# Memory's keys and values as three rounded products, with the low parts of their weights made on GpSimd

## The chip, the cores and the metric

The kernel runs on one core of a Trainium2 chip. The core has a matrix engine (TensorE, PE), a vector engine (VectorE, DVE), a scalar engine (ScalarE, ACT), GpSimd (POOL) and a queue for DMAs (SyncE, SP). Each works through its own instructions in order and waits for the others at semaphores. The metric is the device time of one execution in microseconds (us), as the median of several runs.

## The reference, cut to what matters

The program computes two decoder blocks of one sequence of 512 positions and width 1024. The first block has two layers. Each layer mixes (latent attention with 8 heads beside a causal depthwise convolution of 31 taps over 512 channels), then attends to a memory of 256 rows, then runs a feed-forward part. The second block (attention, retention, 64 experts) is not touched by the change.

```python
def memory_cross_attention(x, mem, w_q, w_kv, w_o):
    B, S, D = x.shape
    M = mem.shape[1]
    q = (x @ w_q).reshape(B, S, XA_HEADS, XA_HEAD_DIM)
    kv = (mem @ w_kv).reshape(B, M, 2, XA_HEADS, XA_HEAD_DIM)
    k, v = kv[:, :, 0], kv[:, :, 1]
    s = jnp.einsum('bshd,bmhd->bhsm', q, k).astype(jnp.float32) * (XA_HEAD_DIM ** -0.5)
    p = jax.nn.softmax(s, axis=-1).astype(v.dtype)
    o = jnp.einsum('bhsm,bmhd->bshd', p, v).reshape(B, S, D)
    return o @ w_o
```

The change concerns `mem @ w_kv`: 256 rows by 1024, times 1024 by 2048, once in each of the two layers. `mem` is the same in both.

## The kernel before

**Two kinds of product.** Most dense products of the program are made of three rounded ones. A float32 matrix is split into a high part (its rounding to the type float32r) and a low part (the float32 value less the high part, rounded too), and `product` issues high x high, high x low and low x high for each block of 128 rows. A product whose operands are not given as pairs is issued once, as plain float32; in the profile each such instruction has two records. Memory's keys and values were of this plain kind.

**Weights come in pieces.** A piece is 128 partitions by up to 2048 numbers (a megabyte) and lies in one of three slots (`piece0` to `piece2`). `pieces` lists them all in the order of use, with a flag that says whether a piece is split. Of a split piece ACT writes the high part into one of three other slots (`split_high`, `piece_high`), and DVE overwrites the piece by its low part (`split_low`). Both are issued one piece ahead: when an engine comes to piece n, it splits piece n+1 (`next_piece`). The memory pieces are not split; there are eight per layer, four of values and four of keys. PE waits for a piece with `piece_ready`.

**The order in a layer's mixer** is written out by hand, engine by engine (`mixer_pe`, `mixer_act`, `mixer_dve`, `mixer_pool`). First come the input projections. In layer 0 the memory is then turned: PE transposes it into four PSUM banks and ACT copies them to `memT`, [128, 8, 256]. Then follow the up projections and 32 attention steps, four for each head, n = 4h + i. In step n:

- PE makes the scores of step n, then four k-blocks of memory's values (n below 16, `half_values_pe`) or keys (from 16 on, `half_keys_pe`), transposes the probabilities of step n-2 and multiplies those of step n-3 with the values.
- DVE adds the mask and takes the maximum, scales it, takes the reciprocal of the sum of step n-1 and issues four convolution taps (`convolve`: gate_acc = hT * weight + gate_acc). The taps last until step 26. In steps 28 to 31 PE turns the convolution's result, and DVE normalises it.
- ACT makes the exponential of step n, scales step n-1 and copies PE's results out of PSUM.
- GpSimd has little to do: a few powers for the norms, the copies of the turned key (`key_turned_pool`) and one multiplication of the turned queries for each group of four heads (`turn_pool`, tile `turn_raw`).

One piece serves four steps. The PSUM banks are handed out in turn (`Banks`): whoever takes one waits until its last reader is done with it.

Of the kernel before, what the change touches and what calls it, by code (L numbers as in the profile page):

```python
# [13 lines left out]
ACT = mybir.ActivationFunctionType  # L14
AX = mybir.AxisListType

P = 128
# [176 lines left out]
class Net:  # L194
# [18 lines left out]
    def at(self, *mark):  # L213
        return self.marks.get(mark, (None, 0)) if self.counting else self.marks[mark]
# [30 lines left out]
    def carve_from(self, offset):  # L245
        self.taken = offset
# [19 lines left out]
    def memory(self):  # L266
# [2 lines left out]
        self.psum = [self.ctx.enter_context(nc.psum_tensor(f"bank{i}", [P, BANK], F32)) for i in range(8)]  # L269
        self.x_tok = self.sb("x_tok", [P, NT, D])  # L270
        memory_at = (nc.sbuf_base + 31) // 32 * 32
        self.memT = self.sb("memT", [P, KD, MEM])
        self.norm_room = self.sb("norm_room", [P, 2 * D])
        self.ident = self.sb("ident", [P, P])
        self.swap_q = self.sb("swap_q", [P, P])
# [19 lines left out]
        carve, carve_from = self.carve, self.carve_from  # L295
        carve_from(XT_LOW_AT)
        self.xT_low = carve("xT_low", KD, S, twin=True)

        carve_from(8 * 256)
        self.angle = carve("angle", S)  # L300
# [190 lines left out]
    def pieces(self):  # L491
# [11 lines left out]
        for layer in range(DEPTH):  # L503
            w = a["mix_w_in"][layer]
            by_rows("latents", w, 0, KD, 0, BANK)
            for c0 in range(0, CONV, 2 * P):
                by_columns("conv gate", w, U0 + CONV + c0, U0 + CONV + c0 + 2 * P)
                by_columns("conv in", w, U0 + c0, U0 + c0 + 2 * P)
            by_columns("memory values", a["xa_w_kv"][layer], D, 2 * D, wants_split=False)
            by_columns("memory keys", a["xa_w_kv"][layer], 0, D, wants_split=False)  # L510
            for half in range(2):
                by_rows("mix out", a["mix_w_o"][layer], 0, KD, half * BANK, (half + 1) * BANK)
            by_columns("cross query", a["xa_w_q"][layer], 0, D)
            for half in range(2):
                by_rows("cross out", a["xa_w_o"][layer], 0, KD, half * BANK, (half + 1) * BANK)
            for f0, f1 in ((0, FH), (FH, FT)):
                for f in range(f0, f1, 2):
                    c0, c1 = f * P, min(f + 2, f1) * P
                    by_columns("ffn gate", a["ffn_w_in"][layer], c0, c1)
                    by_columns("ffn up", a["ffn_w_in"][layer], FFN + c0, FFN + c1)  # L520
                for half in range(2):
                    by_rows("ffn down", a["ffn_w_down"][layer], f0, f1, half * BANK, (half + 1) * BANK)
# [91 lines left out]
        self.next_piece(e, label, self.split_high)  # L614

    def dve_piece(self, e, label):
        self.next_piece(e, label, self.split_low)

    def pe_piece(self, e, label):
        n = e.cursor  # L620
# [509 lines left out]
    def half_keys_pe(self, e, layer, u):  # L1130

        c, k0 = u // 2, u % 2 * (KD // 2)
        if u % 4 == 0:
            self.keys_piece = self.pe_piece(e, "memory keys")
        n = self.keys_piece
        if u % 2 == 0:
            self.banks.take(e, "mem_k", layer, c)
        e.wait_ge(*self.piece_ready(n))
        for m in range(MT):
            e.wait_ge(*self.at("memT", m, 4))  # L1140
        cols = self.piece_cols(n, c % 2 * P, P)
        self.product(e, self.bank("mem_k", layer, c)[:, 0:MEM], lambda k: cols(k0 + k), lambda k: self.memT[:, k0 + k, :],
                     KD // 2, first=(k0 == 0), last=(k0 > 0)).then_inc(*e.tick("pe", "mem_k", layer, c, k0))
        if k0:
            self.banks.give(("mem_k", layer, c), "mem_k", layer, c)
        if u % 4 == 3:
            self.release(e, n)

    def half_values_pe(self, e, layer, u):
# [8 lines left out]
        for b in (0, 4):  # L1158
            e.wait_ge(*self.at("memT", m, b))
        cols = self.piece_cols(n, 0, 2 * P)  # L1160
        self.product(e, self.bank("mem_v", layer, q, m)[:, 0:2 * P],
                     lambda k: self.memT[:, k0 + k, m * P:(m + 1) * P], lambda k: cols(k0 + k), KD // 2,
                     first=(k0 == 0), last=(k0 > 0)).then_inc(*e.tick("pe", "mem_v", layer, q, m, k0))
        if k0:
            self.banks.give(("mem_v", layer, q, m), "mem_v", layer, q, m)
# [28 lines left out]
    def mixer_act(self, e, layer):  # L1194
# [28 lines left out]
        if l == 0:  # L1223
            for m in range(MT):
                for b in (0, 4):
                    e.wait_ge(*at("pe", "memT", m, b))
                    e.activation(self.memT[:, b:b + 4, m * P:(m + 1) * P],
                                 self.bank("memT", m, b)[:, :].rearrange("p (j c) -> p j c", j=4), ACT.Copy).then_inc(
                        *e.tick("memT", m, b))
        for k in range(4):  # L1230
            e.wait_ge(*at("pe", "cT", l, k))
            e.activation(self.cT[:, k, :], self.bank("cT", l, k)[:, :], ACT.Copy, scale=self.col(l, PC_QN + k)).then_inc(
# [49 lines left out]
    def mixer_dve(self, e, layer):  # L1282
# [43 lines left out]
        e.tensor_tensor(kr, kr, self.cos_q[NOPE:QKD, :], ALU.mult).then_inc(*e.tick("kr_cos", l))  # L1326
        e.wait_ge(*e.own())
        e.tensor_tensor(kr, kr, turned, ALU.add).then_inc(*e.tick("kr_rotated", l))
        steps = [(h, i) for h in range(HEADS) for i in range(NT)]
        for n in range(len(steps) + 4):  # L1330
            if n < len(steps):
# [61 lines left out]
    def mixer_pool(self, e, layer):  # L1393
        l = layer
        e.begin(f"mixer{layer}")
        for i in range(NT):
            self.root_pool(e, i, 2, "c", l, i)
        if l:
            e.wait_ge(*self.at(*self.work_free(l)))
        e.wait_ge(*e.own())  # L1400
        e.memset(self.hT[:, :, 0:PAD], 0.0).then_inc(*e.tick("padded", l))
        for j in range(2):
            self.key_turned_pool(e, l, j)
        for g in range(2):
            self.turn_pool(e, l, g)

# [1869 lines left out]
```

## Time and profile before

| | us |
|---|---|
| median of 3 runs | 3255.35 (3254.07 to 3256.84) |
| the profiled execution's own time | 3252.44 |
| its span in the trace | 3250.6 |
| ACT busy, POOL busy | 880.6 (27%), 194.6 (6%) |
| PE's weight loads busy | 2155.0 (66%) |

The span runs from the first to the last instruction of the trace; busy time counts the instructions of an engine, not its waits. Spans of PE are modelled and overlap, so that the distance between the starts of two instructions, and not their duration, is what one costs. The mixers with their attention steps lie at about 0 to 240 us and 800 to 1020 us; the experts of the second block, which load their weights at 430 GB/s, fill the last third.

### The profile page before, as it was taken

How to read it: one execution, taken by the hardware profiler on the slowest of the kernel's cores; microseconds unless marked ns; L12 is line 12 of the kernel's file. 1: busy time of each engine (PE TensorE's matmuls, PEld its weight loads, DVE VectorE, ACT ScalarE, POOL GpSimd, SP SyncE). 2: the span in 40 equal slices, each digit the busy share in tenths (PEclk: the TensorE clock that was granted, in tenths of full speed). 3: DMA queues.
4: the chain of work that ended last, by engine and by line, in shares of the span. 5: the costliest groups of instructions: out<-in, count | busy, mean ns of one | idle time of the engine just before them, and what ended most of it. 6: DMA issues, size and time to landing. Idle time of an engine off the chain costs nothing.

```text
span 3250.6 us, 34881 instructions
## 1 busy us (share of the span) xinstructions
PE 3082.0 (95%) x14749; PEld 2155.0 (66%) x14749; DVE 1389.2 (43%) x2295; ACT 880.6 (27%) x1408; POOL 194.6 (6%) x182
## 2 busy tenths in 40 slices
PE   9999999999999999999999999999999999999995
PEld 7678688887667778888888787887443434344332
DVE  5675553335486553333767665534311111111112
ACT  3452322222244222222244442322111111111111
POOL 0000000000000000000211010000100000000000
PEclk9999999999999999999999999999999999999998
DMA  5122122333222212323222221224999999999997
GB/s 180 52 78 91 65 91 90 100 112 115 65 65 91 78 65 97 98 97 117 85 85 69 67 92 59 67 96 183 377 429 430 430 430 430 430 429 430 430 429 295
DMA packets 191955, 611.05 MB, mean 188 GB/s; under 512 B 13380, under 2 KB 130916, under 8 KB 166960
## 3 DMA queue, kind: packets, MB, share of 16 engines
q1 hardware_dynamic: 177296, 585.65, 46.2%
q10 hardware_dynamic: 9056, 18.83, 1.7%
q0 software_dynamic: 5440, 4.27, 0.4%
q8 instruction: 118, 1.93, 0.2%
q14 instruction: 45, 0.37, 0.0%
HBM read 600.30 MB, written 18.90 MB: 190 GB/s over the span
## 4 chain that ended last, share of the span: by engine, by line
PE 79%; DVE 11%; DMA 3%; ACT 3%; issue 2%; POOL 1%; ACTq 0%; SPq 0%; POOLq 0%; DVEq 0%
PE bank L123 76%; PE bank L126 3%; DVE gate_acc L141 2%; DMA highs<-in_moe_w 2%; DVE x_tok L141 2%; POOL root L138 1%; DVE piece_rounded L138 1%; DVE stat L156 1%; ACT piece_high_rounded L129 1%; DVE probs L144 1%; DVE aprobs L144 1%; ACT probs L129 1%; DVE qs L138 1%; DVE xT_low_rounded L138 0%; DVE small L135 0%
## 5 line engine op out<-in xcount | busy, mean ns | idle before, releaser
L138 DVE TENSOR_TENSOR piece_rounded<-piece,piece_high_rounded 128x2048 fp32r<-128x2048 f32 (+2 forms) x160 | 346.7, 2171 | 528.7 <-ACT piece_high_rounded L129 528.6
L123 PE MATMUL bank<-xT_rounded,piece_high_rounded 128*128 128x512 f32 (+1 forms) x1424 | 541.0, 380 | 11.9 <-DVE xT_low_rounded L138 7.1
L123 PE MATMUL bank<-xT_low_rounded,piece_high_rounded 128*128 128x512 f32 (+1 forms) x1424 | 538.2, 378 | 0.0
L123 PE MATMUL bank<-xT_rounded,piece_rounded 128*128 128x512 f32 (+1 forms) x1424 | 537.9, 378 | 0.0
L138 DVE TENSOR_TENSOR gate_and_hidden<-gate_and_hidden,bank 64x512 f32<-64x512 f32 x64 | 69.2, 1081 | 759.6 <-ACT gate_and_hidden L129 759.5
L129 ACT ACTIVATE piece_high_rounded<-piece 128x2048 fp32r<-128x2048 f32 (+2 forms) x160 | 288.1, 1804 | 254.5 <-DMA piece<-in_ffn_w_down 101.9
L123 PEld LDWEIGHTS bank<-xT_rounded,piece_high_rounded 128*128 128x128 f32 x1424 | 268.9, 189 | 64.0 <-DVE xT_low_rounded L138 8.1
L123 PEld LDWEIGHTS bank<-xT_rounded,piece_rounded 128*128 128x128 f32 x1424 | 268.9, 189 | 49.7
L123 PEld LDWEIGHTS bank<-xT_low_rounded,piece_high_rounded 128*128 128x128 f32 x1424 | 269.0, 189 | 48.3
L123 PE MATMUL bank<-xT,xeT 128*64 128x512 f32 x496 | 240.5, 642 | 54.5 <-issue 54.1
L123 PE MATMUL bank<-tail_pair,xeT 128*64 128x512 f32 x512 | 248.2, 642 | 0.9 <-DVE g L138 0.9
L123 PE MATMUL bank<-piece_high,xeT 128*64 128x512 f32 x512 | 226.1, 594 | 1.9 <-DMA highs<-in_moe_w 1.7
L123 PE MATMUL bank<-highs,xeT 128*64 128x512 f32 x496 | 219.4, 595 | 0.0
L123 PEld LDWEIGHTS bank<-xT,xeT 128*64 128x64 f32 x496 | 70.4, 147 | 188.0 <-issue 187.7
L129 ACT ACTIVATE gate_and_hidden<-bank 64x512 f32<-64x512 f32 x64 | 37.8, 591 | 484.2 <-PE bank L123 484.2
L141 DVE SCALAR_TENSOR_TENSOR gate_acc<-hT,cols,gate_acc 128x512 f32<-128x512 f32 x240 | 163.3, 744 | 0.0
L123 PEld LDWEIGHTS bank<-piece_high,xeT 128*64 128x64 f32 x512 | 67.6, 137 | 131.7 <-issue 131.7
L138 POOL TENSOR_TENSOR root<-root,power 128x1 f32<-128x1 f32 (+2 forms) x60 | 61.0, 1017 | 1456.7 <-DVE root L135 1456.7
L123 PE MATMUL bank<-piece_high_rounded,hidT_rounded 128*128 128x512 f32 x352 | 137.2, 390 | 0.0
L123 PE MATMUL bank<-piece_high_rounded,hidT_low_rounded 128*128 128x512 f32 x352 | 137.0, 389 | 0.0
L123 PE MATMUL bank<-piece_rounded,hidT_rounded 128*128 128x512 f32 x352 | 136.9, 389 | 0.0
L123 PE MATMUL bank<-piece_high_rounded,xT_rounded 128*128 128x512 f32 (+1 forms) x320 | 120.7, 377 | 5.2 <-DVE xT_low_rounded L138 2.7
(340 smaller groups left out, 4825.1 us busy)
## 6 DMA issues: line engine op xcount, KB each, us to landing
tail_pair<-in_moe_w SPq DMA_DIRECT2D x32, 2048.0 KB, 21.6
piece_high<-in_moe_w SPq DMA_DIRECT2D x32, 2048.0 KB, 17.2
highs<-in_moe_w SPq DMA_DIRECT2D x32, 2048.0 KB, 21.7
xT<-in_moe_w SPq DMA_DIRECT2D x31, 2048.0 KB, 17.4
mT_pair<-in_moe_w SPq DMA_DIRECT2D x22, 2048.0 KB, 22.7
pieces<-in_moe_w SPq DMA_DIRECT2D x22, 2048.0 KB, 22.4
memory_norms<-in_moe_w SPq DMA_DIRECT2D x21, 2048.0 KB, 22.6
piece<-in_ffn_w_in SPq DMA_DIRECT2D x40, 1024.0 KB, 4.9
```

The costliest lines, as they stand in the source:

```text
L123: return self.engine.matmul(*a, **k) if self.engine is not None else Nothing()
L126: return self.engine.transpose(*a, **k) if self.engine is not None else Nothing()
L129: return self.engine.activation(*a, **k) if self.engine is not None else Nothing()
L138: return self.engine.tensor_tensor(*a, **k) if self.engine is not None else Nothing()
L141: return self.engine.scalar_tensor_tensor(*a, **k) if self.engine is not None else Nothing()
L144: return self.engine.tensor_tensor_reduce(*a, **k) if self.engine is not None else Nothing()
L156: return self.engine.bn_stats(*a, **k) if self.engine is not None else Nothing()
```

## The change

- The memory pieces are split like the others. ACT makes their high parts in its usual places, one piece ahead.
- Their low parts are not made by DVE (`dve_split` leaves them out) but by GpSimd, with the same subtraction (`memory_splits_pool`).
- The turned memory is split once, in layer 0: ACT writes its high part into `memT`, DVE its low part into a new tile `memT_low`, and the four PSUM banks come free only after that.
- Both products get pairs as operands and so are issued as three rounded products for each block.

```diff
-        self.memT = self.sb("memT", [P, KD, MEM])
+        self.memT = self.sb_twin("memT", [P, KD, MEM])
...
-            by_columns("memory values", a["xa_w_kv"][layer], D, 2 * D, wants_split=False)
-            by_columns("memory keys", a["xa_w_kv"][layer], 0, D, wants_split=False)
+            by_columns("memory values", a["xa_w_kv"][layer], D, 2 * D)
+            by_columns("memory keys", a["xa_w_kv"][layer], 0, D)
...
     def dve_piece(self, e, label):
-        self.next_piece(e, label, self.split_low)
+        self.next_piece(e, label, self.dve_split)
+
+    def dve_split(self, e, n):
+        if not self.plan[n][0].startswith("memory"):
+            self.split_low(e, n)
+
+    def memory_splits_pool(self, e, layer, first, last):
+
+        starts = [n for n, (label, _, _) in enumerate(self.plan[:self.dense]) if label.startswith("memory")]
+        for n in starts[layer * 8 + first:layer * 8 + last]:
+            self.split_low(e, n)
...
-        self.product(e, self.bank("mem_k", layer, c)[:, 0:MEM], lambda k: cols(k0 + k), lambda k: self.memT[:, k0 + k, :],
+        self.product(e, self.bank("mem_k", layer, c)[:, 0:MEM], lambda k: cols(k0 + k),
+                     lambda k: (self.memT[:, k0 + k, :], self.memT_low[:, k0 + k, :]),
                      KD // 2, first=(k0 == 0), last=(k0 > 0)).then_inc(*e.tick("pe", "mem_k", layer, c, k0))
...
-                     lambda k: self.memT[:, k0 + k, m * P:(m + 1) * P], lambda k: cols(k0 + k), KD // 2,
+                     lambda k: tuple(x[:, k0 + k, m * P:(m + 1) * P] for x in (self.memT, self.memT_low)),
+                     lambda k: cols(k0 + k), KD // 2,
...
-                    e.activation(self.memT[:, b:b + 4, m * P:(m + 1) * P],
-                                 self.bank("memT", m, b)[:, :].rearrange("p (j c) -> p j c", j=4), ACT.Copy).then_inc(
-                        *e.tick("memT", m, b))
+                    self.high_of(e, self.memT[:, b:b + 4, m * P:(m + 1) * P],
+                                 self.bank("memT", m, b)[:, :].rearrange("p (j c) -> p j c", j=4)).then_inc(
+                        *e.tick("memT_high", m, b))
...
+        if l == 0:
+            for m in range(MT):
+                for b in (0, 4):
+                    at_ = (slice(None), slice(b, b + 4), slice(m * P, (m + 1) * P))
+                    e.wait_ge(*at("memT_high", m, b))
+                    self.low_of(e, self.memT_low[at_], self.bank("memT", m, b)[:, :].rearrange("p (j c) -> p j c", j=4),
+                                self.memT[at_]).then_inc(*e.tick("memT", m, b))
...
+        self.memory_splits_pool(e, l, 0, 1)
         for j in range(2):
             self.key_turned_pool(e, l, j)
-        for g in range(2):
-            self.turn_pool(e, l, g)
+        self.turn_pool(e, l, 0)
+        self.memory_splits_pool(e, l, 1, 4)
+        self.turn_pool(e, l, 1)
+        self.memory_splits_pool(e, l, 4, 8)
```

On GpSimd, in layer 0's mixer, this stood in a row before (the keys' copies, then the two multiplications of the turned queries, then the norms' powers):

```order
L162 MEMSET hT 128x4x30
L132 COPY heads_k_81<-k_ropeT 32x512
L132 COPY heads_k_82<-k_ropeT 32x512
L138 TENSOR_TENSOR turn_raw<-turn_raw,cos_q 128x512 x2
L138 TENSOR_TENSOR root<-root,power 128x1 x16
```

and this stands there now:

```order
L162 MEMSET hT 128x4x30
L138 TENSOR_TENSOR piece_rounded<-piece,piece_high_rounded 128x2048
L132 COPY heads_k_84<-k_ropeT 32x512
L132 COPY heads_k_85<-k_ropeT 32x512
L138 TENSOR_TENSOR turn_raw<-turn_raw,cos_q 128x512
L138 TENSOR_TENSOR piece_rounded<-piece,piece_high_rounded 128x2048 x3
L138 TENSOR_TENSOR turn_raw<-turn_raw,cos_q 128x512
L138 TENSOR_TENSOR piece_rounded<-piece,piece_high_rounded 128x2048 x4
L138 TENSOR_TENSOR root<-root,power 128x1 x16
```

Eight subtractions of 128x2048 have come in: one ahead of the keys' copies, three between the two multiplications, four behind the second.

On ACT, in the first two attention steps (`probs` are the probabilities, `heads_q` and `heads_k` the next head's queries and keys), before:

```order
L129 ACTIVATE probs_85,small<-probs_85,small 128x128
L129 ACTIVATE heads_q_80<-bank 64x512
L129 ACTIVATE heads_k_82<-bank 64x512
L129 ACTIVATE probs_86,small<-probs_86,small 128x256
L129 ACTIVATE probs_85<-probs_85,small 128x128
```

and now:

```order
L129 ACTIVATE probs_88,small<-probs_88,small 128x128
L129 ACTIVATE piece_high_rounded<-piece 128x2048
L129 ACTIVATE heads_q_83<-bank 64x512
L129 ACTIVATE heads_k_85<-bank 64x512
L129 ACTIVATE probs_89,small<-probs_89,small 128x256
L129 ACTIVATE probs_88<-probs_88,small 128x128
```

A high part has come in at the end of step 0, ahead of the exponential of step 1; the same comes every fourth step. On DVE the attention steps are unchanged; the four low parts of `memT` stand ahead of them.

## Rows read from the trace of the kernel before

**Rows 1.** The page, sections 1 and 4: busy time and the chain's shares

```profile
PE 3082.0 (95%) x14749; PEld 2155.0 (66%) x14749; DVE 1389.2 (43%) x2295; ACT 880.6 (27%) x1408; POOL 194.6 (6%) x182
...
PE 79%; DVE 11%; DMA 3%; ACT 3%; issue 2%; POOL 1%; ACTq 0%; SPq 0%; POOLq 0%; DVEq 0%
```

**Rows 2.** Windows: length, busy PE, PEld, DVE, ACT, POOL, granted clock, DMA share

```profile
106.60:217.40 110.80, 108.90 (x504) 79.02 (x505) 97.20 (x231) 51.17 (x137) 1.27 (x1) 0.98 0.22 68
...
884.70:995.50 110.80, 108.90 (x504) 79.09 (x505) 97.28 (x232) 51.31 (x137) 1.27 (x1) 0.98 0.22 68
106.60:118.20 11.60, 11.60 (x45) 9.15 (x45) 10.62 (x25) 4.12 (x12) 0.00 (x0) 0.85 0.00 0
```

**Rows 3.** Groups of instructions, layer 0's stretch: count, busy us, mean ns

```profile
L141 DVE SCALAR_TENSOR_TENSOR gate_acc<-hT,cols,gate_acc 128x512 f32<-128x512 f32 x106 | 72.2, 743 | 0.0
```

**Rows 4.** Waits in the same stretch: us in total, times, longest

```profile
ACT probs L129 <- DVE small L135: 54.5, 28, 4.2
...
DVE c_tok_rounded L138 <- ACT yT_rounded L129: 5.3, 3, 1.8
```

**Rows 5.** Timeline of PE, one step of memory products: start, us; their group

```profile
118.55 1.89 PE L123 MATMUL bank<-piece,memT 128*128 128x256 f32 x8
...
107.17 3.31 PE L123 MATMUL bank<-piece,memT 128*128 128x256 f32 x8
...
L123 PE MATMUL bank<-memT,piece 128*128 128x256 f32 x103 | 24.4, 379 | 0.0
```

**Rows 6.** Timeline of PE, rounded products of 256 columns in the cross query

```profile
295.77 0.28 PE L123 MATMUL bank<-xT_rounded,piece_high_rounded 128*128 128x256 f32 x1
...
302.85 0.28 PE L123 MATMUL bank<-xT_rounded,piece_rounded 128*128 128x256 f32 x1
```

**Rows 7.** Groups of instructions, 100 to 240 us: costs of high and low parts

```profile
L129 ACT ACTIVATE piece_high_rounded<-piece 128x2048 fp32r<-128x2048 f32 x2 | 3.8, 1904 | 0.0
...
L138 DVE TENSOR_TENSOR c_tok_rounded<-bank,yT_rounded 128x512 fp32r<-128x512 f32 x4 | 2.8, 692 | 6.8 <-ACT yT_rounded L129 6.8
...
L138 DVE TENSOR_TENSOR piece_rounded<-piece,piece_high_rounded 128x2048 fp32r<-128x2048 f32 x1 | 2.3, 2291 | 4.0 <-ACT piece_high_rounded L129 4.0
```

**Rows 8.** Timeline ahead of the first step, layer 0

```profile
91.35 7.10 PE L123 MATMUL bank<-up_kv,cT 128*128 128x512 f32 x16 [1.50 <-ACT cT L129]
...
104.50 0.69 DVE L138 TENSOR_TENSOR turn_sin<-bank,sin_q 128x512 f32<-128x512 f32 x1 [16.13 <-PE bank L123]
```

**Rows 9.** GpSimd's operations by size: groups at 100 to 240 us, and timeline

```profile
L138 POOL TENSOR_TENSOR turn_raw<-turn_raw,cos_q 128x512 f32<-128x512 f32 x2 | 2.5, 1268 | 68.5 <-PE bank L123 68.5
...
L138 POOL TENSOR_TENSOR root<-root,power 128x1 f32<-128x1 f32 x4 | 2.2, 547 | 74.6 <-DVE root L135 74.6
...
0.73 0.10 POOL L162 MEMSET power<- 128x8 f32 x1 [0.29 <-POOLq L3270]
```

**Rows 10.** Timelines of GpSimd and DVE; durations min/median/max of one DVE group

```profile
1728.82 1.68 POOL L138 TENSOR_TENSOR raws<-raws,cos_a 128x512 f32<-128x512 f32 x1 [7.36 <-ACT raws L129]
...
1729.39 2.12 DVE L138 TENSOR_TENSOR ks<-bank,sin_a 32x512 f32<-32x512 f32 x3
...
1743.05 1.75 DVE L138 TENSOR_TENSOR piece_rounded<-piece,piece_high_rounded 128x1536 fp32r<-128x1536 f32 x1
...
1743.06 2.89 POOL L138 TENSOR_TENSOR raws<-raws,cos_a 128x512 f32<-128x512 f32 x1 [5.89 <-ACT raws L129]
...
1925.48 1.29 POOL L138 TENSOR_TENSOR raw_r<-raw_r,cos_r 128x512 f32<-128x512 f32 x1 [3.96 <-ACT raw_r L129]
...
1925.57 1.75 DVE L138 TENSOR_TENSOR qk_r<-qk_r,raw_r 128x512 f32<-128x512 f32 x1
...
L138 DVE TENSOR_TENSOR qk_r<-qk_r,raw_r x8: 693/694/1752, 1921.9 to 1957.5; 128x512 f32<-128x512 f32 x8
```

**Rows 11.** Timeline of DVE, a mask and the next tap

```profile
149.75 0.68 DVE L144 CUSTOM_DVE_ANT_0 probs<-bank,mask_q 128x512 f32<-128x512 f32 x1
...
150.62 1.40 DVE L141 SCALAR_TENSOR_TENSOR gate_acc<-hT,cols,gate_acc 128x512 f32<-128x512 f32 x2
```

More of the change, by code:

```diff
@@ L297, in memory @@
         self.xT_low = carve("xT_low", KD, S, twin=True)
+        carve_from(100 * 256)
+        self.memT_low = carve("memT_low", KD, MEM, twin=True)
         carve_from(8 * 256)
```

## The prediction

> **What bounds the kernel now.** I read the page first, then the stretches in which memory's products are made, engine by engine, then single instructions. TensorE (PE) is busy 3082.0 of 3250.6 us, and 79% of the chain that ended last is its own; VectorE (DVE) has 11% of it [rows 1]. So nearly everywhere PE time taken away is time saved. The change lies in two stretches, one per layer, in which each of 32 attention steps makes a part of the keys or values. From the first scores to the mask of step 27 it lasts 110.8 us, and layer 1 repeats layer 0 to 0.1 us in every engine's time [rows 2]. In these 110.8 us PE is busy 108.9, but DVE 97.2, ScalarE (ACT) 51.2 and GpSimd (POOL) 1.3. PE bounds, with DVE close behind: DVE has only 13.6 us idle. That distance is what the argument turns on. Most of DVE's time is the convolution, 106 taps, four per step up to step 26, 72.2 us [rows 3].
>
> **The products.** A step has four products of memory, each of two records of 256 columns. Eight records take 1.89 us, the last of them 0.38 (a record's mean is 379 ns in [rows 5]), so one starts every (1.89 - 0.38)/7 = 0.216 us and a product costs 0.432. The new product is three rounded ones of 256 columns. The trace has that shape (a 128x128 stationary operand, 256 columns) in the cross query: 60 of them start from 295.77 to 302.85 us [rows 6], one every 7.08/59 = 0.120 us, each with its own weight load. Three are 0.360. A product gets 0.072 us cheaper, a step 0.288, a layer of 32 steps 9.2: 7.8 in the first 27 steps and 1.4 in the last five. PE's need up to step 27 falls from 110.8 to 103.0.
>
> **ACT.** Seven of the eight new high parts lie in the stretch, at 1.9 us [rows 7] 13.3 us, and 51.2 becomes 64.5 of 110.8. ACT waits there 54.5 us for DVE [rows 4], which hides them. Behind each of them stands the exponential of the next step, which may go 1 us later; PE turns its result only two steps on. A high part must also wait until the piece three before has been used, but so must its own load. Cost 0; without the cover 13.
>
> **memT.** DVE makes four low parts of 128x512 from PSUM, 0.69 us each by the nearest row [rows 7], from 88.4 us on, where it is idle for 16.1 us. The four PSUM banks come free from 89.1 to 91.2; the products that take them start at 91.35, the first one first [rows 8]. Cost 0, at worst 1 us, once.
>
> **GpSimd's low parts by themselves.** A 128x512 operation with two inputs takes 1.268 us there, one with a single column 0.547, a memset of 8 columns 0.10 [rows 9]. No row has 2048 columns. From above: 4 x 1.268 = 5.07. From below, 0.547 taken as the fixed part: 0.547 + 4 x 0.721 = 3.43. With 0.10 fixed: 0.10 + 4 x 1.168 = 4.8. I take 4.8, as the 1.268 row is the same kind of operation and the 0.547 row is a power, not a subtraction. The first of a layer's eight falls before the stretch, while DVE waits for PE [rows 8]: cost 0. PE needs the next piece four steps, over 15 us, after ACT is told to make its high part; 1.9, 4.8 and 2.7 for four taps in the way make 9.4, so GpSimd should be in time. On GpSimd's own queue the turned queries (two multiplications per layer) now stand behind three splits, all done by then.
>
> **What they do to DVE.** The rows show that the two engines don't work side by side on SBUF. At 1743.06 us GpSimd started a 1.27 us operation 0.01 us after DVE had started on two SBUF tensors; it took 2.89, DVE's 1.7 and then 1.2 of its own. The other way round, at 1925.57, 0.09 after GpSimd had started, DVE's addition of two SBUF tensors took 1.75 in place of 0.69: GpSimd's rest of 1.1 first and then its own time in full. But three DVE operations with one input in PSUM took 2.12 together from 1729.39 on, as ever, with GpSimd at work until 1730.5 [rows 10]. Whoever starts first keeps the other out to the end. The taps have two SBUF inputs, hT and gate_acc. So a low part on GpSimd holds back all taps until it ends, and only what DVE does on PSUM or on single columns can pass: the mask, its scale and its reciprocal, 149.75 to the next tap at 150.62, 0.9 us [rows 11]. It takes 4.8 - 0.9 = 3.9 us from DVE, more than the 2.29 [rows 7] that DVE would need to make the low part itself.
>
> The Trainium skill, "SBUF — State Buffer", section "Who interferes with whom", states that a DVE instruction with two SBUF inputs contends with a GpSimd instruction that reads SBUF, and the later of the two is blocked until the first is over. By that rule, the trace agrees: 1.75 us in place of 0.69. The same rule speaks against this change. The skill's "GPSIMD Engine Reference", section 3.1, gives 4497 ns for an fp32 tensor_tensor of 2048 elements; an estimate by it has 3.6 us in place of 3.9 and a sum lower by 4 us, and no row here shows that size.
>
> **Sum.** Seven low parts lie in the stretch: 7 x 3.9 = 27.3. DVE has 97.2 + 27.3 = 124.5 us of work, PE 103.0: DVE becomes the bound. Of its 13.6 us of idle time 5.3 were waits for ACT's yT [rows 4], the rest mostly waits for PE; with PE ahead most of it goes, and I keep 1.5. 126.0 - 110.8 = +15.2. The last five steps have neither taps nor a split by GpSimd, and PE gains its 1.4 there: +13.8 per layer, +27.6 for both. The profiled execution's own time is 3252.4 (span 3250.6 and 1.8 around it), 2.9 below the median of 3255.35. That gives 3280.0 by its own time and 3283 as a median.
>
> The ends of this mechanism: with 3.43, 7 x 2.5 = 17.5 and no idle time left, 97.2 + 17.5 - 110.8 - 1.4 = +2.5 per layer, 3260. With 5.07, nothing passing beside it and the 5.3 us of waits kept, 97.2 + 35.5 + 5.3 - 110.8 - 1.4 = +25.8 per layer, 3307.
>
> **Rivals.** (1) The splits are as good as hidden, and PE's gain stands: 2 x 9.2 = 18.4, 3237. It holds if a split takes less than (103.0 - 97.2)/7 = 0.8 us from DVE. For it: PE bounds now, and some of a split may fall into DVE's gaps. Against: 0.8 is a sixth of a split, and the taps fill three quarters of DVE's busy time. (2) Gain and loss cancel: a split takes near (110.8 + 1.4 - 97.2)/7 = 2.1 us, since a long GpSimd operation runs faster than the short rows say or starts when DVE waits; 3255. (3) It is worse than the sum, and slower: GpSimd gets in only after a whole chain of taps, the low part is late and PE waits for the piece, or PE's longer waits lower its clock at the wrong moment. In the stretch's first 11.6 us the granted clock was 0.85, so half speed for 3.5 us [rows 2], and eight records took 3.31 us in place of 1.89 [rows 5]: +1.4. Seven of these still leave PE at 103.0 + 9.9 = 113, under DVE's 126; they count only where DVE waits for just that step. From one late piece or cold step per head on it is 7 x 1.4 x 2 = 20 more, 3303 and above. (4) The rounded products are not shorter than now, as the stationary operand changes each time. Those of [rows 6] change it too; 1 in 50, and it would cost only the 2.8 us of the tails where DVE bounds.
>
> **How the numbers follow.** DVE held back, 3260 to 3307: 0.72, the fourth rival with it. Worse, over 3307: 0.08. Cancelled, 3249 to 3260: 0.10. Hidden, about 3237: 0.10. A measurement of this kernel can tell about 0.2%, or 6.5 us, from no change, which is 3249 to 3262. So faster has the hidden case, 0.10; same the cancelled one, 0.10, as the forecast's edge up to 3262 weighs little; slower the rest, 0.80. The range of 3256 to 3306 leaves out the hidden case, the worst one and half of the cancelled one, and adds nothing for the runs' own spread of 3 us.
>
> **What would show it.** In the profile of the changed kernel: memory's records 0.120 us apart; low parts of 128x2048 on GpSimd at 4.8 us, longer where one begins beside a tap; about seven taps per layer of 3 to 5.5 us in place of 0.74; the stretch 126 us long, DVE busy about 124 of it, blocked time included; PE idle some 20 us in it in place of 1.9, put down to DVE or to ACT's probabilities; everything outside the two stretches as before. The forecast is wrong if the taps keep 0.74 us (first rival), if GpSimd's spans are about 3 us (second), or if PE waits for piece_rounded from GpSimd itself (third).

## The result, and the profile after

The changed kernel is slower: 3306.5 us (median of four runs, 3301.8 to 3312.4) against 3254.7 us in the same session, a ratio of 1.0161 [1.0148, 1.0174], +51.8 us. The forecast was +27.6 and 3283, with a range up to 3306. The profiled execution of the changed kernel is its longest, 3312.4 us of its own time, 59.9 above that of before.

The page of the changed kernel: engines, chain of waits, and the taps' group.

```profile
PE 3091.6 (93%) x15005; PEld 2171.2 (66%) x15005; DVE 1441.2 (44%) x2299; ACT 907.8 (27%) x1424; POOL 267.8 (8%) x198
...
PE 75%; DVE 12%; issue 4%; DMA 4%; ACT 2%; POOL 2%; ACTq 0%; SPq 0%; POOLq 0%; DVEq 0%
...
L141 DVE SCALAR_TENSOR_TENSOR gate_acc<-hT,cols,gate_acc 128x512 f32<-128x512 f32 x240 | 196.3, 880 | 0.0
```

PE's own share of the chain falls from 79% to 75% [rows 1], and a tap takes 880 ns in the mean, though nothing was changed in it. The windows say where the time lies: the two stretches up to the mask of step 27, each with its tail behind it up to the low part of the last yT. Columns: bounds and length, then busy time and count of PE, weight loads, DVE, ACT and POOL, the granted clock, the share and rate of DMA.

```profile
106.80:243.60 136.80, 113.53 (x625) 85.50 (x625) 121.82 (x231) 63.08 (x144) 33.17 (x8) 0.90 0.19 62
243.60:268.30 24.70, 19.12 (x115) 15.52 (x116) 11.94 (x34) 12.08 (x29) 2.20 (x4) 0.86 0.13 43
...
916.40:1053.20 136.80, 113.97 (x624) 86.01 (x625) 122.06 (x231) 63.17 (x144) 33.17 (x8) 0.89 0.19 62
1053.20:1075.40 22.20, 18.85 (x119) 14.65 (x118) 11.98 (x35) 12.17 (x29) 2.19 (x4) 0.88 0.14 48
```

The same two tails before:

```profile
217.40:239.90 22.50, 18.50 (x111) 14.04 (x110) 11.97 (x35) 12.27 (x29) 2.19 (x4) 1.00 0.25 88
...
995.50:1020.50 25.00, 21.00 (x111) 15.81 (x110) 11.91 (x35) 12.21 (x29) 2.19 (x4) 0.86 0.22 79
```

Each stretch grew from 110.8 to 136.8, +26.0 where +15.2 was expected. DVE's busy time rose from 97.2 [rows 2] to 121.8, so 24.6 came from the seven splits. Its idle time did not fall: 13.6 before, 136.8 - 121.8 = 15.0 now. The tails changed by +2.2 and -2.8, the longer one of either kernel at a granted clock of 0.86. That leaves 59.9 - 52.0 + 0.6 = 8.5 us outside, in stretches that the change doesn't touch: 3.3 us of it between the two mixers, the rest nearly all behind the second. The 60 us from 388.35 us on had a granted clock of 0.97, the same 60 us before one of 1.00, which makes 0.03 x 60 = 1.8 us. Ahead of the second mixer it was 0.94 in place of 0.97, as much again, and these two are the 3.3 us.

The first row is of after, the second of before:

```profile
388.35:448.35 60.00, 57.73 (x244) 43.66 (x243) 33.62 (x55) 15.42 (x24) 4.55 (x3) 0.97 0.18 59
```

```profile
359.90:419.90 60.00, 57.66 (x252) 44.50 (x253) 35.42 (x58) 15.76 (x26) 4.55 (x3) 1.00 0.21 67
```

All kernels here have such pieces in varying places. What makes up the rest of the 8.5 us is open. The medians differ by 51.8, 8.1 less than the two profiled executions, and the two stretches (52.0) and the tails (-0.6) come to 51.4 of it.

Now single instructions of after: start, duration, engine, line, operation, and in brackets the idle time before and who ended it.

```profile
147.16 4.55 POOL L138 TENSOR_TENSOR piece_rounded<-piece,piece_high_rounded 128x2048 fp32r<-128x2048 f32 x1 [13.21 <-ACT piece_high_rounded L129]
```

```profile
147.23 0.42 DVE L144 CUSTOM_DVE_ANT_0 probs<-bank,mask_q 128x256 f32<-128x256 f32 x1
147.58 0.09 DVE L144 DVE_READ_ACCUMULATOR2_ANT small<- 128x1 f32 x1
147.69 0.15 DVE L135 TENSOR_SCALAR small<-small 128x1 f32<-128x1 f32 x1
147.77 0.15 DVE L153 RECIPROCAL small<-small 128x1 f32<-128x1 f32 x1
147.84 4.43 DVE L141 SCALAR_TENSOR_TENSOR gate_acc<-hT,cols,gate_acc 128x512 f32<-128x512 f32 x1
```

GpSimd's low part ends at 151.71. The mask with one input in PSUM and the single columns pass beside it in their usual time. The tap has to wait until 151.7 and then works its 0.7. The seven holds of layer 0 are 4.2, 3.4, 3.7, 4.3, 3.7, 1.9 and 3.7 us. Five fall on a tap. The first and the fourth fall on the sum that makes the turned queries (`heads_q<-turn_raw,turn_sin`, two SBUF inputs too), which takes 4.91 and 5.00 us in place of 0.68.

DVE's waits in the first stretch (total, times, longest):

```profile
DVE c_tok_rounded L138 <- ACT yT_rounded L129: 5.2, 3, 1.8
DVE turn_sin L138 <- PE bank L123: 5.1, 1, 5.1
DVE probs L144 <- PE bank L123: 2.8, 3, 1.8
DVE heads_q L138 <- POOL turn_raw L138: 0.7, 1, 0.7
```

The 5.3 us for yT [rows 4] are all still there, and the wait for the turned queries, 3.4 us before, has become 5.1. These two, 2.8 us of waits for scores and a little rest are the idle time that was to go. The products are as cheap as said. Three records make one product, and they start 0.12 us apart:

```profile
107.80 0.28 PE L123 MATMUL bank<-piece_high_rounded,memT_rounded 128*128 128x256 f32 x1
107.92 0.28 PE L123 MATMUL bank<-piece_rounded,memT_rounded 128*128 128x256 f32 x1
108.04 0.28 PE L123 MATMUL bank<-piece_high_rounded,memT_low_rounded 128*128 128x256 f32 x1
```

### The profile page after: what moved, and what is told of

It reads as the page before. It is cut to its first block, busy times and chain, and to the rows that moved or that the text cites. A ratio compares the mean times of both kernels' runs of the same rounds, so it can differ in the third digit from the quotient of the medians.

```text
span 3310.6 us, 35445 instructions
## 1 busy us (share of the span) xinstructions
PE 3091.6 (93%) x15005; PEld 2171.2 (66%) x15005; DVE 1441.2 (44%) x2299; ACT 907.8 (27%) x1424; POOL 267.8 (8%) x198
## 4 chain that ended last, share of the span: by engine, by line
PE 75%; DVE 12%; issue 4%; DMA 4%; ACT 2%; POOL 2%; ACTq 0%; SPq 0%; POOLq 0%; DVEq 0%
PE bank L123 72%; DVE gate_acc L141 3%; PE bank L126 3%; DMA highs<-in_moe_w 3%; DVE x_tok L141 1%; POOL root L138 1%; DVE piece_rounded L138 1%; ACT piece_high_rounded L129 1%; DVE heads_q L138 1%; DVE stat L156 1%; DVE probs L144 1%; DVE aprobs L144 1%; DVE qs L138 1%; ACT probs L129 0%; DVE xT_low_rounded L138 0%
## 5 line engine op out<-in xcount | busy, mean ns | idle before, releaser
L129 ACT ACTIVATE piece_high_rounded<-piece 128x2048 fp32r<-128x2048 f32 (+2 forms) x176 | 318.5, 1813 | 254.1 <-DMA piece<-in_ffn_w_down 102.4
L123 PE MATMUL bank<-xT,xeT 128*64 128x512 f32 x496 | 237.2, 635 | 59.9 <-issue 59.4
L141 DVE SCALAR_TENSOR_TENSOR gate_acc<-hT,cols,gate_acc 128x512 f32<-128x512 f32 x240 | 196.3, 880 | 0.0
L168 POOL DMA_INDIRECT y_rows<-outs,slot_index x64 | 62.7, 980 | 852.0 <-ACT ehidT L129 716.0
## 6 DMA issues: line engine op xcount, KB each, us to landing
pieces<-in_moe_w SPq DMA_DIRECT2D x22, 2048.0 KB, 22.5
```

The source lines that it names most:

```text
L123: return self.engine.matmul(*a, **k) if self.engine is not None else Nothing()
L129: return self.engine.activation(*a, **k) if self.engine is not None else Nothing()
L141: return self.engine.scalar_tensor_tensor(*a, **k) if self.engine is not None else Nothing()
L168: return self.engine.indirect_dma_start(*a, **k) if self.engine is not None else Nothing()
```

## The experiments

Theory and rivals. (A) GpSimd's reads of SBUF shut out DVE's operations with two SBUF inputs; DVE's work plus waits that stand in its order are the length of the stretch. (B) The loss comes from PE: slower products, or its clock. (C) DVE's own low parts would be cheaper. (D) The idle time is a matter of order. "Stretch" below is the one of layer 0, from the first scores to the mask of step 27.

### DVE makes the low parts: in its usual place, and behind the taps

```diff
     def dve_split(self, e, n):
-        if not self.plan[n][0].startswith("memory"):
-            self.split_low(e, n)
+        self.split_low(e, n)
...
-        self.memory_splits_pool(e, l, 0, 1)
...
-        self.memory_splits_pool(e, l, 1, 4)
...
-        self.memory_splits_pool(e, l, 4, 8)
```

> The changed kernel, but DVE makes the low parts of memory's weights itself (one piece ahead, as for all others), GpSimd none. Theory A (GpSimd's reads shut DVE out): a low part costs DVE 2.2 us in place of the 3.5 that it lost to GpSimd, seven per stretch: 97.2 + 7 x 2.2 = 112.6 us busy, and with the 15 us of idle time that stayed in the changed kernel 127.6, against 136.8: about 9 us per layer less than the changed kernel, near 3288. Rival B (what made it slow is on ACT or PE: the high parts, PE's slower clock): no change from 3306. All taps back at 0.74 us in either case.

Measured: 3320.6, ratio 1.0215 [1.0198, 1.0232], slower than with GpSimd. Both numbers of the expectation missed. The window and DVE's first wait:

```profile
106.20:249.50 143.30, 113.13 (x625) 85.44 (x625) 114.00 (x239) 63.09 (x144) 1.30 (x1) 0.89 0.17 55
...
DVE piece_rounded L138 <- ACT piece_high_rounded L129: 22.0, 7, 3.3
```

DVE works less, 114.0 in place of 121.8, but is idle for 29.3. The low part stands ahead of the taps of its step, and the high part it needs is made by ACT in the same step: 3.1 us of waiting, seven times, with four ready taps queued behind it. The second kernel moves the call behind the taps:

```diff
-            if n < len(steps) and n % 4 == 0:
-                self.dve_piece(e, "memory values" if n < 16 else "memory keys")
             self.convolve(e, l, taps, 4)
+            if n < len(steps) and n % 4 == 0:
+                self.dve_piece(e, "memory values" if n < 16 else "memory keys")
```

> As the run with the low parts on DVE, but each one stands behind the four taps of its step and not ahead of them. That run took 3320.6, and DVE waited 22.0 us in the first stretch for ACT's high part of the same step. Theory D: this wait of 3.2 us a piece goes, 143.3 becomes about 124 to 128, and both layers give 3320.6 - 32 to 38, so 3283 to 3289, below the changed kernel, since a low part costs DVE 2.2 us in place of 3.5. Rival E: it stays at 3305 or more.

Measured: 3285.6, ratio 1.0093 [1.0078, 1.0109], 35 us faster than the first of the two and 21 faster than the change.

```profile
106.70:234.60 127.90, 109.64 (x613) 83.17 (x614) 112.76 (x238) 63.04 (x144) 1.28 (x1) 0.91 0.18 59
...
DVE piece_rounded L138 <- ACT piece_high_rounded L129: 3.8, 6, 0.6
```

So (C) holds only with the order: 2.3 us on DVE do cost less than the 3.5 that GpSimd takes from it, unless a wait of 3.1 comes with them.

### No low parts of memory's weights

```diff
-        for n in starts[layer * 8 + first:layer * 8 + last]:
-            self.split_low(e, n)
+        return
...
         high = self.piece_high(n).rearrange("p (t n) -> p t n", t=t)
+        if self.plan[n][0].startswith("memory"):
+            low = high
...
     def piece_ready(self, n):
+        if self.plan[n][0].startswith("memory"):
+            return self.at("high", n)
```

> The changed kernel without the low parts of memory's weights: nobody makes them, and the products take the high part in their place (the second of three products has the wrong operand; the count and shape of products stay). PE waits for the high part only. Theory A, with DVE idle 13 to 15 us per stretch for reasons that no faster PE removes: stretch 97.2 + 14 = 111, so no gain from PE's cheaper products at all, 3252 to 3258. Rival C (the prediction's view, PE bounds and its gain is real once nobody is in DVE's way): stretch 103, tails 1.4 less, 3237. Rival B (ACT's high parts or the clock cost the time): 3290 and above.

Measured: 3258.1 (ten runs), ratio 1.002 [1.001, 1.003].

```profile
106.20:217.00 110.80, 101.98 (x625) 78.09 (x625) 97.12 (x231) 62.83 (x144) 1.29 (x1) 0.98 0.24 74
```

Its median is 5.6 us above that of the kernel before in its session (3252.5), and that is not in the stretch: most of it lies between the mixers, where two pieces of 60 us had a granted clock of 0.97 in place of 1.00. This is the run that contradicts the prediction's first paragraph. PE has 7 us less work in the stretch (102.0 against 108.9) with the whole rest of the change in place but no low parts, and the stretch is 110.8 us long, to the tenth what it was. DVE's 97.1 and its 13.7 idle are those of before as well. So PE was not what set the stretch: DVE's order was, with its waits for yT (5.3), the turned queries (3.4) and a few for scores. It also puts all of the 26 us on the low parts, and none on the products, against (B). PE's clock has a share of 1.7 us in them, shown further down.

### GpSimd work beside the old kernel: reads, or writes alone

Seven dummy operations per layer, four steps apart, into a tile that nobody reads. The first kernel:

```diff
+        for j in range(first, last):
+            e.wait_ge(*self.at("p_exp", layer, 4 * j))
+            e.wait_ge(*e.own())
+            e.tensor_tensor(self.spare, self.memT[:, :, :], self.memT[:, :, :], ALU.subtract).then_inc(*e.tick())
```

The second has two memsets in place of each subtraction:

```diff
+                e.memset(self.spare[:, :, :], 0.0).then_inc(*e.tick())
```

> The kernel before, its products and splits untouched, but GpSimd makes seven subtractions of 128x2048 per layer (memT less memT into a spare room; nobody uses or waits for them), each after ACT's exponential of step 0, 4, ..., 24. Theory A: each shuts the taps out for about 3.5 us, DVE busy 121 to 122 us in the stretch, stretch about 135, so +22 to +26 us per layer, 3300 to 3308. Rival B: GpSimd beside DVE costs nothing, 3255.

> As the run with GpSimd's reads, but in place of each subtraction two memsets of 128x2048 into the same spare room: GpSimd writes SBUF at the same places of the program and reads nothing. Theory A in its narrow form (it is GpSimd's reading that shuts out DVE's second SBUF input): taps stay at 0.74 us, 3255. A wider form (any GpSimd access shuts DVE out): taps stretched by up to GpSimd's busy time, some us per step, 3275 or more.

Measured: reads 3293.9, ratio 1.0135 [1.0118, 1.0152]; writes 3253.3, ratio 1.0005 [0.9995, 1.0014]. Both windows have GpSimd busy for some 27 us. Of the reads, the window, one operation, and the taps' durations (min/median/max):

```profile
106.40:237.90 131.50, 118.83 (x499) 83.80 (x500) 119.71 (x231) 51.03 (x137) 27.48 (x8) 0.91 0.17 57
...
125.67 3.60 POOL L138 TENSOR_TENSOR spare<-memT 128x2048 f32<-128x2048 f32 x1 [13.16 <-ACT probs L129]
...
L141 DVE SCALAR_TENSOR_TENSOR gate_acc<-hT,cols,gate_acc x106: 729/746/4118, 107.6 to 236.0; 128x512 f32<-128x512 f32 x106
```

Of the writes:

```profile
106.40:217.00 110.60, 107.67 (x504) 77.93 (x505) 97.33 (x232) 51.27 (x137) 26.54 (x15) 1.00 0.22 69
...
107.97 3.67 POOL L162 MEMSET spare<- 128x2048 f32 x2 [2.37 <-ACT probs L129]
...
L141 DVE SCALAR_TENSOR_TENSOR gate_acc<-hT,cols,gate_acc x240: 729/746/750, 65.4 to 992.3; 128x512 f32<-128x512 f32 x120
```

Seven subtractions of 3.60 us in a kernel whose products were left alone bring 22.5 us on DVE and 20.7 on the stretch: 3.2 us each and not 3.5, and the run is 6 us under its expected 3300 to 3308. DVE's idle time is 11.8, as its waits for scores fall from 2.9 to 0.9, while those for yT (5.2) and for the turned queries (3.5) stay. Two memsets in each place, as long together, bring nothing, and no tap is over 750 ns. What holds the taps is what GpSimd reads, not that it is busy. The Trainium skill, "SBUF — State Buffer", section "Who interferes with whom", names a GpSimd instruction that reads SBUF as one side of the conflict; the memsets here agree with that, taps at 729 to 750 ns beside them.

### The waits later in DVE's order, in the new kernel and the old

yT's low part goes behind the step's taps, and the four taps of step 13 go ahead of the turned queries.

```diff
                     if h == 3:
+                        self.convolve(e, l, taps, 4)
                         self.turn_dve(e, l, 1)
...
+            if n < len(steps) and n % 4 == 0:
+                self.dve_piece(e, "memory values" if n < 16 else "memory keys")
+            self.convolve(e, l, taps, 0 if n == 13 else 4)
             if 3 <= n < len(steps) + 3:
                 h, i = steps[n - 3]
...
                     self.low_of(e, self.yT_low[h // 2], self.bank("y", l, h // 2)[:, :], self.yT[h // 2]).then_inc(
                         *e.tick("y_split", l, h // 2))
-            if n < len(steps) and n % 4 == 0:
-                self.dve_piece(e, "memory values" if n < 16 else "memory keys")
-            self.convolve(e, l, taps, 4)
```

> The changed kernel with DVE's order changed at two places: in the steps in which DVE makes yT's low part, it does so after its four taps and not before them, and in step 13 its four taps stand ahead of the turned queries. Theory D (the stretch is DVE's busy time plus waits that stand in DVE's own order in front of taps, 5.2 us for yT and 5.1 for the turned queries, and that a faster PE can't shorten): most of these 10.3 us per layer vanish, 3306 - 16 to 20 = 3286 to 3290. Rival E (the idle time is PE's lateness, from its clock of 0.90 and its waits): the same idle time turns up at other places, 3300 to 3308.

> The kernel before with the same two changes of DVE's order and nothing else. The run without low parts kept the stretch at 110.8 us although PE had 9 us less to do, so under theory D DVE's order sets the stretch here too, and PE's real need is below 110.8: 5.3 + 3.4 us of waits per layer could go, as far as PE lets them. PE busy is 108.9 with overlapping spans, so 2 to 8 us per layer, 3237 to 3249. Rival E, and the prediction's view that PE bounds the kernel before: 3252 to 3255.

Measured: in the new kernel 3288.7, 1.011 [1.0095, 1.0126], so 18 us of the 52 are gone; in the old one 3243.0, 0.9963 [0.995, 0.9977]. The windows, first new, then old:

```profile
105.90:234.10 128.20, 109.50 (x615) 83.05 (x616) 121.52 (x231) 62.84 (x144) 33.17 (x8) 0.91 0.21 66
```

```profile
106.60:214.00 107.40, 107.38 (x499) 78.26 (x500) 97.08 (x231) 52.18 (x139) 1.27 (x1) 0.98 0.22 69
```

In the new kernel DVE's idle time falls from 15.0 to 6.7, at the same busy time. In the old one the stretch falls by 3.4 only, DVE's waits for scores grow from 2.9 to 6.7, and PE is busy for all of it: here, and not before, PE bounds, which the next run tests by taking work from PE. So (D) holds. The yT waits are not PE being late. One of them is 1.75 us each time: the mask starts ACT's exponential, and only behind it do the scaling and yT's high part stand in ACT's queue, while DVE asks for yT right behind the mask.

### Both: no low parts, and the waits late

The two edits above (`low = high`, and the two moves) on the changed kernel.

> The run without low parts of memory's weights (the high part stands in for them, so the values differ; count and shape of the products stay), with DVE's order changed as in the other two. PE's need is 9.2 us per layer smaller than in the kernel before, DVE's 97.2 the same. Theory D: the stretch falls to 101 to 105 us, 3258 - 12 to 20, 3238 to 3246, and lower than the kernel before with the same order by whatever PE's cheaper products are worth. Rival E: 3252 to 3258, as without the change of order.

Measured: 3236.4, ratio 0.9948 [0.9933, 0.9963], 2 us under the range expected.

```profile
106.40:209.00 102.60, 98.92 (x618) 76.75 (x619) 97.09 (x231) 62.72 (x144) 1.30 (x1) 1.00 0.23 73
```

Without the waits, PE's cheaper products are worth what was refused to them above: 102.6 against 107.4 for the stretch, 6.6 us over the whole kernel against the old one with late waits. That is the most the rounded products can bring if the low parts are free and only these two waits move.

### GpSimd's low parts in eight short instructions

```diff
-            self.split_low(e, n)
+            e.wait_ge(*self.at("high", n))
+            e.wait_ge(*self.at("landed", n))
+            flat, high, part = self.piece_flat(n), self.rounded(self.piece_high(n)).bitcast(F32), SLOT // 8
+            for c in range(0, SLOT, part):
+                e.tensor_tensor(self.rounded(flat[:, c:c + part]), flat[:, c:c + part], high[:, c:c + part],
+                                ALU.subtract).then_inc(*(e.tick("split", n) if c + part == SLOT else e.tick()))
```

> The changed kernel, each low part on GpSimd made by eight instructions of 128x256 in place of one of 128x2048. The port theory says whoever starts first keeps the other out for the whole instruction, so with short ones the two engines take turns: no tap over 1.5 us, the low part's end later than 4.6 us after its start, and about the same total of 3 to 3.5 us lost by DVE per piece. 3300 to 3310, as the changed kernel. Rival F (it is the length of one lock that hurts, since PE and ACT then run dry): 3285 to 3295.

Measured: 3280.3, ratio 1.0085 [1.007, 1.0101]: 26 us faster than in one instruction, and faster than either number expected.

```profile
106.50:235.00 128.50, 109.35 (x625) 81.41 (x625) 110.72 (x231) 63.28 (x144) 53.41 (x57) 0.93 0.20 66
...
109.91 7.88 POOL L138 TENSOR_TENSOR piece_rounded<-piece,piece_high_rounded 128x256 fp32r<-128x256 f32 x8 [4.20 <-ACT piece_high_rounded L129]
```

A split now takes GpSimd 7 to 8 us, as it waits for taps in between, but costs DVE only 13.5/7 = 1.9 in place of 3.5. A hold can end when a short instruction ends, and more of them pass while DVE works on PSUM or waits. DVE's idle time is 17.8, as the waits for the turned queries (6.1) and the scores (4.5) grew: GpSimd uses them, but they are not gone.

### What adds up

Three last kernels put the pieces together. The first has the low parts on DVE behind the taps with both waits late; the second is the old kernel with both waits late and, for its part in the tail, the first low part of the mix's output weights moved behind the norm of step 29; the third has this order too, on the new kernel with the low parts in eight.

```diff
-            if n < len(steps) and n % 4 == 0:
+            if n < 28 and n % 4 == 0:
                 self.dve_piece(e, "memory values" if n < 16 else "memory keys")
...
+            if n == 29:
+                self.dve_piece(e, "memory keys")
```

> The changed kernel with the low parts on DVE behind the taps, and with the waits for yT and the turned queries behind the taps as well. DVE's 97.2 + 7 x 2.2 = 112.6 us in the stretch and 4 to 7 us of waits that are left: 117 to 120 against 127.9 without the second change. If the two add up: 3285.6 - 16 to 20 = 3266 to 3270, still slower than the kernel before, because DVE has more work there than PE. If PE's gain shows here: below 3253.

> The kernel before with the waits late, as in the run of 3243.0, and one wait more put late: in step 28 DVE waits 4.3 us for ACT's high part of the output projection's first piece with the masks of step 29 behind it; here it makes this low part behind the norm of step 29. Theory D: 2 to 3 us per layer less, 3237 to 3240. If PE and ACT set the last five steps anyway: 3241 to 3245.

> The changed kernel with everything that helped so far: each low part on GpSimd in eight instructions (26 us less by itself), the waits for yT and the turned queries behind the taps (18 us less by itself), and the output projection's first low part behind the norm of step 29 (8 us less on the kernel before). If the three add up: 3306.5 - 52 = 3254, level with the kernel before and 20 us above the kernel before with the two changes of DVE's order (3234.8). Then the rounded products don't pay here as long as DVE makes the convolution. If idle time, and not the port, was the bigger part of the loss: below 3245.

| | us | ratio | stretch, layer 0 | DVE busy | idle |
|---|---|---|---|---|---|
| low parts on DVE, waits late | 3274.8 | 1.0067 [1.0052, 1.0083] | 120.9 | 113.7 | 7.2 |
| old kernel, waits and step 29 | 3234.8 | 0.9941 [0.9928, 0.9955] | 107.4 | 97.1 | 10.3 |
| eight parts, waits and step 29 | 3265.8 | 1.0032 [1.002, 1.0043] | 121.0 | 113.3 | 7.7 |

The second is the fastest of all here and beats both kernels, by 19 us (against 3254.1 in its session) and 72, a little more than expected. The step-29 move takes its tail from 22.6 us, with the two other moves alone, to 19.7, at PE 19.07 busy:

```profile
213.90:233.60 19.70, 19.07 (x116) 15.06 (x115) 11.99 (x34) 11.45 (x27) 2.18 (x4) 1.00 0.29 107
```

The first and the third fall short. In the third the gains should have summed to 3280.3 - 18 - 8 = 3254. Its layer-0 mixer ends 9.5 us earlier than with eight parts alone, and layer 1's takes 9.0 less, of 26/2 = 13 each. Part of the gap is that with fewer waits less of GpSimd's work falls into them: DVE busy 113.3 in place of 110.7 in layer 0's stretch. Between the two mixers the kernel took 4.9 us more, where one piece of 60 us had a clock of 0.97 and another one of 0.94, both 1.00 with eight parts alone: 0.09 x 60 = 5.4 us. Some 1 us per layer is not explained, nor are the 5 to 9 us by which the first missed its number. No version with rounded memory products came near the old kernel with its waits moved.

## Why the prediction was wrong, step by step

- **The products, the mechanism and its size: right.** A product takes 0.36 us where PE's clock is full. GpSimd's low part took 4.55 us (4.8 taken, 3.43 and 5.07 as ends), the taps were held as said, and DVE lost 24.6 in the stretch (27.3 taken). This term was 2.7 us per layer too high and is not why the sum was too low. The Trainium skill's "GPSIMD Engine Reference", section 3.1, has 4497 ns for 2048 elements; this trace has 4551 in the median.
- **"With PE ahead most of it goes, and I keep 1.5": this step failed.** 15.0 us of DVE's idle time stayed in place of 1.5: 13.5 per layer, 27 us in all. The prediction had counted 5.3 of the 13.6 as yT waits, and dropped them too. They hang on the order of DVE and ACT. The wait for the turned queries ends a chain of PE products that start only when ACT's probabilities are there: in the run without low parts PE stood idle for 2.50 us ahead of them, in place of 0.70 before, and the wait was 3.4 in both. Moving the two kinds of wait took 8.3 us per layer out of the changed kernel's idle time, and PE being 7 us cheaper took none out of it. With 24.6 and 15.0 put in, 97.2 + 24.6 + 15.0 = 136.8.
- **"PE bounds, with DVE close behind": wrong.** PE's 108.9 of 110.8 is modelled busy time, and not all of it is work: with late waits the same products show 107.4, and taking work from PE then did shorten the stretch, to 102.6. Taking work from PE alone left 110.8 as it was. DVE's 97.2 + 13.6 had just as good a claim to that length, and the run with late waits showed it: PE's bound was at 107.4. As a result the 7.8 us of PE's gain was not there to be had, and the hidden-case rival of 3237 rested on a gain worth nothing in this order of DVE's work: the kernel without low parts is at 3258.
- **ACT's high parts "cost 0": right.** With all of them in place and no low parts the stretch is 110.8 us, as before.
- **The tails, -1.4 each: not seen.** They went +2.2 and -2.8: 22.5 us at a granted clock of 1.00 before and 24.7 at 0.86 after in layer 0, 25.0 at 0.86 and 22.2 at 0.88 in layer 1. DVE waits 4.0 us there for a high part of the mix's output weights, 4.1 after; moving that wait did shorten the tail. What differs between the kernels is a wait for PE's scores, 1.5 before and 3.8 after in layer 0, 4.1 and 1.2 in layer 1: it is long in the two tails that have a clock of 0.86 and are the longer ones. Whether the cheaper products bring anything here is open.
- **memT, "cost 0":** the stretch starts at 106.8 in place of 106.6. Right.
- **PE's clock, the third rival: there, but small.** The granted clock in the stretch was 0.90. PE waits 21.1 us for ACT's probabilities and is at half speed after such a wait, records 0.21 apart in place of 0.12:

```profile
117.00 0.47 PE L126 MATMUL bank<-ident,probs 128*128 128x128 f32 x1 [4.41 <-ACT probs L129]
...
119.19 0.41 PE L123 MATMUL bank<-piece_rounded,memT_rounded 128*128 128x256 f32 x1
119.40 0.41 PE L123 MATMUL bank<-piece_high_rounded,memT_low_rounded 128*128 128x256 f32 x1
```

Mostly DVE is the one that is late, and then this costs nothing. It counts once per layer, in the products ahead of the turned queries. The first row is of after, at a granted clock of 0.68, the second of before, at 1.00:

```profile
163.34 5.40 PE L123 MATMUL bank<-cT,up_q 128*128 128x512 f32 x8
```

```profile
153.10 3.70 PE L123 MATMUL bank<-cT,up_q 128*128 128x512 f32 x8
```

The 1.7 us between them are the 1.7 by which DVE's wait grew from 3.4 to 5.1. Layer 1 shows the same, 5.39 and 3.70. ACT's high part, which stands directly ahead of the copy `turn_raw` there, is not the reason: it stands there in the run without low parts too, where these products take 3.70 us and the wait is 3.4.

- **The range.** Its upper end kept the yT waits of 5.3 beside the largest split. It did not keep the rest of the idle time, though nothing in the rows said that it would go, and so the measured time falls just outside it.
- **"More than the 2.29 that DVE would need":** true of the work, wrong of the place. In its usual place DVE's low part cost more than GpSimd's.

Open are most of the gap between the first of the last three kernels and its number, what the products bring in the tails, and why a GpSimd subtraction of 2048 columns takes 3.60 us in the dummy and 4.55 in the change: the dummy reads one tensor twice and writes plain float32, and the two differences weren't tried apart.

## What to carry to other kernels

Here the length of a stretch was the busy time of one engine plus the waits that stand in its order. Before idle time is written off as "the other engine is late", follow each wait to what releases it: a chain that goes through a second engine's queue stays when a third engine gets faster, and here it cost nothing to move it behind work that was ready. A busy share of 98% on an engine whose spans are modelled doesn't show that it bounds; taking a little work from it, and nothing else, tells. Moving work to GpSimd beside a DVE that works on two SBUF inputs took more from DVE than the work would need there, and short instructions cost DVE about half of what one long one did (1.9 in place of 3.5 us).

## What the runs showed of the hardware

- A GpSimd instruction that only writes leaves DVE alone: two 128x2048 memsets take 3.67 us, and 240 taps beside fourteen such pairs stay between 729 and 750 ns.
- 128x256 subtractions on GpSimd get in between back-to-back taps. Eight take some 7 to 8 us beside taps, and the longest tap is 1.31 us, against 4.43 with one instruction of 128x2048.
- PE's granted clock falls in short pieces far from any change, in other places from one kernel to the next: the 60 us above with 0.97 in place of 1.00 cost some 1.8 us. Outside the stretches and their tails the two profiled executions differ by 8.5 us, of which such pieces are a part, and that is more than some of the effects looked for.
